# A sparse mixer with its weight slots reordered, its key order reversed and its attention cut into one-bank units

### What is the reference?

```python
kc = compress_blocks(k_cmp, pos_k, w1_k, w2_k)      # 15 compressed keys: windows of 32 tokens, step 16
vc = compress_blocks(v_cmp, pos_v, w1_v, w2_v)
...
sc = einsum('bgrqd,bgcd->bgrqc', qb, kc) * scale + head_bias(dist_c)
p_c = masked_softmax(sc, dist_c >= 0)
o_c = einsum('bgrqc,bgcd->bgrqd', p_c, vc)
...
# with 256 tokens every block of 64 is selected, so both branches see all keys up to t
ss = einsum('bgrqd,bgqkd->bgrqk', qb, kg) * scale + bias_s
o_s = einsum('bgrqk,bgqkd->bgrqd', masked_softmax(ss, mask_s), vg)
sw = einsum('bgrqd,bgkd->bgrqk', qb, kwb) * scale + head_bias(dist_w)
o_w = einsum('bgrqk,bgkd->bgrqd', masked_softmax(sw, mask_w), vwb)
o = gb[..., 0:1] * o_c + gb[..., 1:2] * o_s + gb[..., 2:3] * o_w
...
mo = memory_attention(qm, mem_n, w_kv)              # 4 heads over 256 memory tokens
x = x + concatenate([mix, mo], axis=-1) @ w_out
```

### What does the change do?

The stream order becomes `nsa_a`, `cmp_k`, `cmp_v`, `nsa_b`. The memory attention, the gates, the compression and the compressed scores are issued between the slots of the two projections, and the values' turns at their end. The keys of both branches and the compressed keys are written in reverse order, so that a row of the bias table can be read as it lies; VectorE subtracts scores and bias into SBUF (a negated sum) and takes the minimum, and the flip product is gone. A unit is now one PSUM bank of 512 columns: four heads by 128 keys for the first half of the queries, or two heads by 256 keys for the second. There are twelve of them and four banks. Half of the first two slots of `out1` is added between the last units. At the kernel's start the matrix of ones is made by a memset instead of a load, the first weight slot is asked for before the vectors, the table load of ScalarE waits for nothing, and TensorE runs 20 products of zeros. The silu of the compression is made from an exponent, an add, a reciprocal and a product. The projection's queries are scaled in ScalarE's copy.

```diff
-          ("mem_kv1", 4), ("nsa_in", 12), ("cmp_k", 2), ("cmp_v", 2), ("out1", 6), ("ffn1", 33),
+          ("mem_kv1", 4), ("nsa_a", 6), ("cmp_k", 2), ("cmp_v", 2), ("nsa_b", 6), ("out1", 6), ("ffn1", 33),
...
+        self.banks = (2, 0, 1, 3)
+        kinds = [(g, branch, kind) for g in range(2) for branch in range(2) for kind in ("late0", "late1", "early")]
+        self.units = [self.unit(m, n, *kind) for n, kind in enumerate(kinds)]
+
+    def unit(self, m, n, g, branch, kind):
+
+        ring = n % 4
+        first = kind == "early"
+        at = (g * 4, g * 4 + 4) if first else (g * 4 + 2 * int(kind[-1]), g * 4 + 2 * int(kind[-1]) + 2)
+        half, count, keys = (0, 4, P) if first else (1, 2, S)
+        space = m.WRK[:, self.banks[ring], :]
+        area = lambda x: x[:, ring * 512:(ring + 1) * 512]
+        turned = area(m.SIDE[:, :, :].rearrange("p b t -> p (b t)")).rearrange("p (h k q) -> p h k q", h=count, q=P)
+        return Unit(space=space, view=heads(space, count), prob=heads(area(m.AR[4]), count),
+                    stats=m.tiny[:, 288 + 8 * ring:296 + 8 * ring], scale=1.0,
+                    gate=self.gates[:, half, at[0]:at[1], 1 + branch], turned=turned, group=2 * branch + g, half=half,
+                    bias=self.table[:, at[0]:at[1], P:P + keys], heads=at)
...
+    def add_out(name, u, first, blocks):
+        te.wait_ge(s.split, SLOTS[name][u] + 1)
+        te.wait_ge(s.mix_low, MIXED[name][0] + u + 1)
+        add_down(SLOTS[name][u], lambda kk: [x[:, (first + 2 * u + kk) % 12, :] for x in (m.XH, m.XL)], blocks)
...
-        project(SLOTS["nsa_in"], copied("nsa_in"), "mix1")
-        te.wait_ge(s.copied, COPIED["nsa_in"][1])
...
+        project(SLOTS["nsa_a"], bank_free, "mix1", beside={1: raw_gates, 2: memory_values, 4: mem_scores(0), 5: mem_scores(1)})
+        te.wait_ge(s.copied, a0 + 4)
+        compress(0, 0, SLOTS["cmp_k"][0])
+        compress(0, 1, SLOTS["cmp_k"][1])
+        te.wait_ge(s.copied, a0 + 5)
+        compress(1, 0, SLOTS["cmp_v"][0])
+        mem_turn(0)
+        compress(1, 1, SLOTS["cmp_v"][1])
+        te.wait_ge(s.nsa_gate_exp, 1)
+        turn_hidden(0)
+
+        def bank_free_b(u):
+            if u == 0:
+                return (s.copied, a0 + 6)
+            return (s.cmp_silu, u) if u < 3 else (s.copied, b0 + u - 2)
+
+        def first_beside():
+            mem_half(0)
+            turn_hidden(1)
+
+        def second_beside():
+            mem_turn(1)
+            compressed()
+
+        def third_beside():
+            mem_half(1)
+            compressed_scores()
+
+        def last_beside():
+            te.wait_ge(s.cs_diff, 1)
+            turn_values(0)
...
+        project(SLOTS["nsa_b"], bank_free_b, None, ring=2,
+                beside={0: first_beside, 1: second_beside, 2: third_beside, 4: turn_compressed, 5: last_beside})
+
+        def scores(n):
+            u = w.units[n]
+            g, branch = u.heads[0] // 4, u.group // 2
+            keys = m.PROJ[:, 12 + 2 * branch + g, S - u.keys:S]
+            for h in range(u.count):
+                last = mm(u.view[:, h, :], w.q[:, u.heads[0] + h, u.half * P:(u.half + 1) * P], keys)
+            last.then_inc(s.scored, 1)
...
-        flip = m.c("flip")
-        for a in range(TT2):
-            y0 = 31 + P * (1 - a)
-            mm(w.sc[a], flip, w.table[:, :, y0:y0 + 16 * (NCMP - 1) + 1:16], skip_group_check=True)
-            for h in range(NH):
-                last = mm(w.sc[a][:, h, :], w.q[:, h, a * P:(a + 1) * P], w.kcT[:, h // 4, :], False, True,
-                          skip_group_check=True)
-            last.then_inc(s.cs, 1)
-            te.wait_ge(s.cs_prob, a + 1)
-            for h in range(NH):
-                last = te.transpose(m.WRK[0:NCMP, h // 4, (h % 4) * P:(h % 4 + 1) * P], w.pc[a][:, h, :], ident)
-            last.then_inc(s.cs_turned, 1)
-            te.wait_ge(s.cs_out, a + 1)
...
-            for b in range(2):
-                mm(u.view[:, 2 * b:2 * b + 2, :], flip, w.table[:, g * 4 + 2 * b:g * 4 + 2 * b + 2, y0:y0 + u.keys],
-                   skip_group_check=True)
-            for h in range(4):
-                last = mm(u.view[:, h, :], w.q[:, g * 4 + h, u.half * P:(u.half + 1) * P], w.kvp[:, block, 0:u.keys],
-                          False, True, skip_group_check=True)
-            return last
...
+        units = len(w.units)
+        for n in range(2, units + 3):
+            if n == 3:
+                te.wait_ge(s.vt_out, 2)
+            if n < units:
+                scores(n)
+            if n < units + 2:
+                turn(n - 2)
+            if n >= 3:
+                values(n - 3)
+            if n == units:
+                te.wait_ge(s.heads_out, 1)
+                open_sums(range(2))
+                add_out("out1", 0, 8, range(4))
+            if n == units + 1:
+                add_out("out1", 1, 8, range(4))
...
     te.wait_ge(s.made, 1)
-    te.wait_ge(s.loaded["vec"], 16)
-    te.wait_ge(s.loaded["first_cst"], 16)
+    for _ in range(5):
+        open_sums()
+    te.wait_ge(s.made, 2)
     sum_of_squares("mem0")
     project(SLOTS["mem_kv0"], copied("mem_kv0"), "mem0", {1: lambda: sum_of_squares("mix0")}, release=True)
...
+            if at >= 12 and at < 20:
+                dst = dst[:, :, ::-1]
+            if at < 8:
+                copy(dst, sums, scale=SCALE).then_inc(s.copied, 1)
+            else:
+                copy(dst, sums).then_inc(s.copied, 1)
...
+        def weigh_unit(n):
+            u = w.units[n]
+            ac.wait_ge(s.maxed, base + n + 1)
+            for h in range(u.count):
+                last = ac.activation(u.prob[:, h, :], u.prob[:, h, :], ACT.Exp, bias=u.max[:, h:h + 1], scale=-1.0,
+                                     accum_out=u.total[:, h:h + 1])
+            last.then_inc(s.weighted, 1)
+
+        def turned(n):
+            u = w.units[n]
+            ac.wait_ge(s.turned, base + n + 1)
+            copy(u.turned, u.space.rearrange("p (h k q) -> p h k q", h=u.count, q=P)).then_inc(s.turned_copied, 1)
+
+        weigh_unit(0)
+        weigh_unit(1)
+        values(1)
+        for n in range(2, units + 2):
+            if n < units:
+                weigh_unit(n)
+            turned(n - 2)
+            if n == units - 1:
+                ac.wait_ge(s.heads_out, 1)
+                mix_high(2, 8, w.mixed(m, 2))
+            if n == units:
+                mix_high(3, 8, w.mixed(m, 3))
...
+        def least(n):
+
+            u = w.units[n]
+            ve.wait_ge(s.scored, base + n + 1)
+            ve.scalar_tensor_tensor(u.prob, u.view, -1.0, u.bias, ALU.mult, ALU.subtract).then_inc(*own.up())
             ve.wait_ge(*own.now())
-            ve.tensor_scalar(mx, mx, NEG / 10, None, ALU.max).then_inc(*own.up())
-            ve.wait_ge(*own.now())
-            ve.tensor_tensor(pc, w.sc[a], over_cols(mx, NCMP), ALU.subtract).then_inc(s.cs_diff, 1)
-            ve.wait_ge(s.cs_exp, a + 1)
-            ve.tensor_reduce(tot, pc, AX_X, ALU.add).then_inc(*own.up())
-            ve.wait_ge(*own.now())
-            ve.tensor_scalar(tot, tot, 1e-30, None, ALU.max).then_inc(*own.up())
-            ve.wait_ge(*own.now())
-            ve.reciprocal(tot, tot).then_inc(*own.up())
-            ve.wait_ge(*own.now())
-            ve.tensor_tensor(tot, tot, w.gates[:, a, :, 0], ALU.mult).then_inc(*own.up())
-            ve.wait_ge(*own.now())
-            ve.tensor_tensor(pc, pc, over_cols(tot, NCMP), ALU.mult).then_inc(s.cs_prob, 1)
-
-        def values(u):
-            if u.group in (2, 3):
-                g = u.group % 2
-                ve.wait_ge(s.valued_out, u.group)
-                last = ve.tensor_copy(m.MIX[:, 4 * g:4 * g + 4, :], w.out[:, 4 * g:4 * g + 4, :])
-                if g:
-                    last.then_inc(s.mixed, 1)
-
-        ve.wait_ge(s.cs_sum, 1)
-        attend(w.units, "sparse", values)
+            ve.tensor_reduce(u.max, u.prob, AX_X, ALU.min).then_inc(s.maxed, 1)
+
+        least(0)
+        least(1)
+        divide(w.units[0], base + 1)
+        for n in range(2, units + 1):
+            if n < units:
+                least(n)
+            divide(w.units[n - 1], base + n)
+            if n == 9:
+                ve.wait_ge(s.valued_out, 1)
+                ve.tensor_copy(m.MIX[:, 0:4, :], w.out[:, 0:4, :]).then_inc(s.heads_out, 1)
```

More of the change, by code:

```diff
@@ L90 @@
 INVERSES = 4
-UNITS = columns([("gated", 2), ("sparse", 10), ("latent", 4)])[0]
+UNITS = columns([("memory0", 2), ("memory1", 2), ("sparse", 12), ("latent", 4)])[0]
+SPARSE_AT = (8, 10, 20, 22, 0, 2, 4, 6, 12, 14, 16, 18)
 @dataclass
@@ L373 @@
     half: int
+    bias: bass.AP = None
+    heads: tuple = ()
     @property
@@ L402, in __init__ @@
         self.hid_t = [small[0:30, 384 + n * P:384 + (n + 1) * P] for n in range(2)]
+        self.sigmoid = [small[0:30, 640 + n * P:640 + (n + 1) * P] for n in range(2)]
         self.blk = [m.AR[4][:, n * 1024:n * 1024 + 960] for n in range(2)]
@@ L414, in __init__ @@
```

(176 more changed lines are left out.)

395 lines of the change are left out of this document (214 added, 181 removed).

### What did one profiled run look like?

The page is one execution under the profiler, slowest core; times in us unless marked ns, Lnnn a source line. Parts: engine busy times, 40 slices in busy tenths (PEclk is TensorE's granted clock), DMA queues, the critical chain, the costliest instruction groups (busy, mean ns, idle before and its releaser), DMA issues.

```text
span 2214.3 us, 38028 instructions
## 1 busy us (share of the span) xinstructions
PE 2095.1 (95%) x16460; PEld 2025.9 (91%) x16460; DVE 1419.5 (64%) x2095; ACT 1038.9 (47%) x1602; POOL 146.3 (7%) x230
## 2 busy tenths in 40 slices
PE   7999999999977899999999998858999999999999
PEld 7999999999955899999999998738999899999999
DVE  5786478885523488888778778335666655555454
ACT  5564455455423455564445445234444544555443
POOL 0005001100000001101110110200000000000000
PEclk9999999999968999999999999879999999999999
DMA  6441348874400468868887884304776454444553
GB/s 237 153 153 39 131 189 307 302 262 172 174 36 0 181 231 307 304 225 317 308 300 254 304 303 173 115 0 155 257 257 232 156 184 179 152 153 152 175 187 134
DMA packets 74531, 434.48 MB, mean 196 GB/s; under 512 B 8435, under 2 KB 8579, under 8 KB 34300
## 3 DMA queue, kind: packets, MB, share of 16 engines
q1 hardware_dynamic: 46604, 329.79, 41.0%
q0 software_dynamic: 27472, 100.69, 13.8%
q10 hardware_dynamic: 288, 1.57, 0.2%
HBM read 430.95 MB, written 1.06 MB: 195 GB/s over the span
## 4 chain that ended last, share of the span: by engine, by line
PE 86%; DVE 9%; ACT 3%; DMA 1%; issue 1%; SPq 0%; ACTq 0%; DVEq 0%
PE WRK L481 57%; PE ACC L481 27%; DVE low L1626 2%; DVE AR L1648 1%; ACT AR L1277 1%; DVE PROJ L1812 1%; DVE AR L1790 1%; PE WRK L688 1%; DMA raw<-in_weights 1%; DVE XL L1643 1%; ACT high L1112 0%; ACT AR L1112 0%; ACT PROJ L1112 0%; DVE MRING L1703 0%; DVE tiny L1779 0%
## 5 line engine op out<-in xcount | busy, mean ns | idle before, releaser
L481 PE MATMUL WRK<-XH,high 128*128 128x256 f32 x3320 | 954.5, 287 | 28.4 <-DVE XL L1643 27.5
L481 PE MATMUL WRK<-XL,high 128*128 128x256 f32 x3320 | 946.0, 285 | 0.0
L481 PE MATMUL WRK<-XH,low 128*128 128x256 f32 x3320 | 945.7, 285 | 0.0
L1626 DVE TENSOR_TENSOR low<-raw,high 128x1024 fp32r<-128x1024 f32 x618 | 728.8, 1221 | 279.6 <-ACT high L1112 278.9
L1112 ACT ACTIVATE high<-raw 128x1024 fp32r<-128x1024 f32 x618 | 617.7, 1048 | 263.5 <-DMA raw<-in_weights 161.0
L481 PEld LDWEIGHTS WRK<-XH,high 128*128 128x128 f32 x3320 | 644.3, 194 | 38.1 <-issue 29.6
L481 PEld LDWEIGHTS WRK<-XL,high 128*128 128x128 f32 x3320 | 644.5, 194 | 1.5 <-issue 1.2
L481 PEld LDWEIGHTS WRK<-XH,low 128*128 128x128 f32 x3320 | 643.9, 194 | 0.0
L481 PE MATMUL ACC<-HIDH,high 128*128 128x256 f32 x1232 | 351.0, 285 | 1.1 <-DVE HIDL L1717 1.1
L481 PE MATMUL ACC<-HIDL,high 128*128 128x256 f32 x1232 | 348.6, 283 | 0.0
L481 PE MATMUL ACC<-HIDH,low 128*128 128x256 f32 x1232 | 348.6, 283 | 0.0
(11 more groups left out here) (278 smaller groups left out, 1770.1 us busy)
## 6 DMA issues: line engine op xcount, KB each, us to landing
raw<-in_weights SPq DMA_DIRECT2D x309, 1024.0 KB, 4.9
MRING<-in_wmod POOLq DMA_DIRECT2D x184, 512.0 KB, 5.2
PROJ<-bias_line POOLq DMA_DIRECT2D x1, 1536.0 KB, 8.7
cst<-in_cst SPq DMA_DIRECT2D x1, 1502.5 KB, 15.8
SIDE<-in_mem SPq DMA_DIRECT2D x4, 256.0 KB, 3.8
X<-in_x SPq DMA_DIRECT2D x1, 1024.0 KB, 11.0
SIDE<-in_mem POOLq DMA_DIRECT2D x1, 1024.0 KB, 5.3
SIDE<-in_ctx ACTq DMA_DIRECT2D x1, 1024.0 KB, 4.8
```

Source lines behind the costliest of these rows:

```text
L481: return te.matmul(out, lhsT, rhs, start=start, stop=stop, **kw)
L1626: last = ve.tensor_tensor(m.low[:, n % RAW, cols], m.raw[:, n % RAW, cols], m.high[:, n % HIGH, cols].bitcast(F32), ALU.subtract)
```

### How long did it take before?

| | |
|---|---|
| time, median of 3 runs (lowest to highest) | 2215.74 us (2213.6 to 2215.81) |
| time of the profiled execution | 2215.64 us |
| its span | 2214.3 us |
| PE / PEld busy | 2095.1 us (95%) / 2025.9 us (91%) |
| DVE / ACT busy | 1419.5 us (64%) / 1038.9 us (47%) |
| POOL busy | 146.3 us (7%) |
| mean granted TensorE clock | 0.965 |

### Faster or slower?

Faster: a run takes 3.1% less time than it did.

The changed kernel takes 2144.88 us (median of 4 runs, 2142.59 to 2147.72), the kernel before in the same comparison 2214.67 us. The ratio is 0.9688, with a 95% interval of 0.967 to 0.9706: 69.8 us less.

What follows compares the result with a forecast made beforehand. Latency was taken to bound layer 1's sparse mixer: 15 + 20 + 36 + 9 = 80 us plus 5 us of waits against 146, so 61 us less, perhaps 1 more at the start; predicted 2154 us, range 2138 to 2174.

Steps and rivals of the forecast that it cites:

- Latency sets this stretch, and the low clock stretches what PE work there is.: Layer 1's sparse mixer, between projection and down projection: the chain of waits bounds its 146.2 us, and half clock lengthens TensorE's work.
- The 10 us that the prediction read: Kernel before, 630 to 640 us: TensorE busy 6.4 us of 10 at half clock, taken as evidence of latency.
- The sum: 80 us of work and 5 us of waits: Layer 1's mixer: 15 compression, 20 compressed scores and memory, 36 units, 9 filling and draining, plus 5 waits; 61 us less.
- Compression, memory, compressed scores and the waits beside the projection: Between projection slots: compression about 15 us, compressed scores, memory attention, turns and opening sums about 20, waits 5.
- The units with filling and draining: The twelve 512-column units of the mixer: 36 us, and about 9 us of filling and draining.
- The pace of a unit: Mixer units with four in flight: about 3 us each with small stalls, 36 us for twelve.
- its prices: Work per 512-column unit: about 2.4 us on VectorE, about the same on TensorE at full clock, less on ScalarE.
- filling and draining together: Start and end of the twelve units: about 9 us, part of it under the half slots of the down projection.
- Both bias products of the units leave PE: Mixer units: TensorE no longer runs the two bias products; the wide ones alone took 9.0 us.
- At the start ... may give 1 us.: Kernel start: earlier root table, memset ones and earlier clock warm-up may together give 1 us.
- The warm-up: Kernel start: TensorE's clock warmed up earlier, counted among three edits that together may give 1 us.
- The strongest way to end slower: Rebuilt stretch: half clock throughout and ScalarE and VectorE queues blocking at every slot, some 10 us slower, 2226 us; slower 0.02.

### Why was the prediction right, and which of its steps were off?

Forecast were 2154 us with a range of 2138 to 2174 and a chance of 0.97 of faster. Measured were 2144.88 us, 69.8 us less than before.

**The main cause, as measured.** The change took TensorE's waits out of the sparse mixer, and with them the low clock. The kernel before ran the mixer as chains behind one another: each attention unit's scores, maximum, exponent, division, turn, copy and values, and compression, compressed scores and memory attention as chains of their own. From the mixer's projection to the end of the down projection TensorE was idle 38.3 of 252.1 us; in the changed kernel it is idle 9.6 of 188.5 us. Of the 63.6 us between them, 28.7 are this idle time; an estimate from busy times and clocks gives some 21 us to the clock and some 14 us to work taken off TensorE, the bias products above all.

By place, most of it doesn't lie in the units. Compression, compressed scores and the end of the memory attention took 83.0 us by themselves. Between the slots of the projection they add 33.6 us, and 4.5 us of opening sums (the products of zeros and the compressed values that start the output sums) moved into the units' stretch: some 45 us less. The units took 63.3 us and take 47.4 us now, with their drain and without those opening sums: some 16 us less, or 21 if the last units' values, 4.9 us counted with the memory's end before, go to them. The down projection is 2.8 us shorter. With the memory attention alone put behind the projection, the changed kernel took 2160.1 us (ratio to the kernel before 0.9744 instead of 0.9688), 12 us more: its waits came back there, 6.3 us of idle time in 20.7 us, at a clock of 0.84. The compression and the compressed scores were not moved by themselves; their share is read from the two traces.

The new units, for their part, need the depth. The change issues the scores of a unit three units ahead of the values. With one unit ahead, ScalarE's copies of the turned weights one unit earlier and all else as changed, the kernel took 2201.8 us (ratio 0.9938): 55 us more, and only 14 us are left of the gain. That isn't the depth's share of the 69.8 us. In that kernel VectorE takes the bias and minimum of the next unit ahead of the division of the last, so a round of 7.8 us carries one unit of 512 columns; the kernel before divides first, and its rounds of 15.1 to 16.4 us carried two units, 1536 columns. Its units took 63 us for the same columns, those of the one-ahead kernel 87 us. With the bias alone back on TensorE the changed kernel took 2152.4 us (0.9712), 5 us more by the ratio. These are each worth in the presence of the others and need not add up to 69.8. Two-bank units with more depth weren't tried; the four banks of `WRK` hold no more than two of them.

**"Latency sets this stretch, and the low clock stretches what PE work there is."** Held. The 10 us that the prediction read, at a clock of 0.50, were part of the compressed scores; the units themselves had 0.82. In the kernel before, TensorE was idle 38.3 us of the 146.2 us between the projection and the down projection, and busy the other 107.9 at a clock of 0.50 to 0.83. Filling its waits with products of zeros gave a clock of 1.00 in the units and 10.7 us less, about a sixth of the gain, with the compressed scores still at 0.81. In the changed order with one unit ahead, such fillers gave back 23 of the 55 us: waits cost twice, once as idle time and once as the clock that they bring down. The Trainium skill, on the page "TensorE: Matmul & The Clock Gate", section "What's actually happening", says of this clock that "the default state is throttled, and activity releases the throttle"; the fillers, which do nothing but keep TensorE active and took the units from 0.82 to 1.00, agree.

**The sum: 80 us of work and 5 us of waits in place of the 146 us between the projection and the down projection.** Right to 3 us: with the projection and the down projection `out1` around it the stretch lost 63.6 us, 61 were forecast. Compression, memory, compressed scores and the waits beside the projection were put at 40 us and took 33.6 (516.35 to 619.25 us, less the 69.35 us of bare projection before), and 4.5 us of the opening sums, which were in that term, fell to the next stretch. The units with filling and draining were put at 45 us and took 51.9 us with those sums, 37.7 for the units and the sums and 14.2 for the drain. So both terms were within 3 us like for like. The pace of a unit, 2.7 us, was forecast as about 3, and its prices, 2.4 us each of VectorE and TensorE, came out as 2.2 and 2.3 us (24.2 and 25.5 us busy over eleven units). The drain was mis-sized: 9 us for filling and draining together were forecast, and it took 14.2 us alone, of which TensorE works 9.6, a part of that for `out1`. The forecast time was 9 us above the measured one; the other 6 us of that are the kernel before, 1 us faster in this comparison, the stages after `out1`, 3 us, and 2 us between the difference of the spans and that of the medians.

**"Both bias products of the units leave PE", priced by their busy time.** They were a real gain, but smaller than their rows. Leaving them out of the kernel before gave 8 to 9 us of about 13.5 us busy, with the clock of the units down to 0.75 from 0.82. Putting the bias back on TensorE in the changed kernel cost 5 us by the ratio for 10.2 us of work (0.85 us a unit); some 4.5 us of it fitted into the time for which TensorE had waited.

**"At the start ... may give 1 us."** It gave 1.4 us (the products behind the second norm began at 44.70 instead of 46.07 us). The warm-up did not do what it was counted for: after the products of zeros and the squares TensorE waited 5.1 us, and its dense products began at a clock of 0.50.

**What was left out.** The 3 us after `out1`, where nothing was changed. Small differences in the clock of later stages show there; no run here isolates them.

**"The strongest way to end slower": half clock throughout and queues of ScalarE and VectorE that block at each slot.** It didn't come. The clock of the rebuilt stretch was 0.91 to 1.00 in each part. The blocking is seen at the drain: VectorE's copy of the last heads stands behind the low half of a weight slot, whose high half ScalarE rounds only behind its own copy of the last values. The chain has 4.6 us from the last values to the next product:

```profile
666.59 0.02 ACT MIX L1231
...
667.08 1.06 ACT high L1231
...
668.16 2.36 DVE low L1839 x2
670.52 0.61 DVE MIX L2340
...
671.18 29.12 PE ACC L501 x218
```

Of these 4.6 us, 3.4 are the rounding of a slot that the next product doesn't need. It is what is left of the old waits; another order there wasn't tried.

### What carries over to other kernels?

Count how many units lie between the scores and the values of one unit, and follow the round by the order of each engine's own queue: here an order that looked like two units in flight was a round of one, 7.8 us a unit instead of 2.7, because of what stood first in VectorE's queue. Where TensorE waits in every round, price the waits twice, since its granted clock falls as well; fillers tell the two parts apart (23 and 32 of the 55 us that the missing depth cost here). Small chains that touch little of TensorE go beside a dense stream of products, where they cost their work and not their waits (12 us for the memory attention). Then read from the trace at which place the time was saved: an edit taken back can cost far more than its part of the gain, as the 55 us for the depth did, where the units as a whole gained 16 to 21.

### What did the runs show of the hardware that was not expected?

A warm clock is lost in one wait. At the start the changed kernel runs 20 products of zeros and then the squares. The changed kernel, columns as above:

```profile
5.00:10.00 5.00, 5.00 (x25) 3.54 (x23) 0.00 (x0) 1.84 (x6) 0.00 (x0) 1.00 0.89 338
10.00:16.00 6.00, 0.88 (x5) 0.48 (x3) 3.79 (x6) 3.60 (x6) 0.00 (x0) 0.90 1.02 432
16.00:20.00 4.00, 4.00 (x17) 3.93 (x18) 4.00 (x12) 2.23 (x6) 0.00 (x0) 0.50 1.03 438
20.00:24.00 4.00, 4.00 (x29) 3.98 (x28) 3.33 (x6) 4.00 (x10) 0.00 (x0) 0.79 0.97 347
```

TensorE was busy at 1.00 up to 10 us, did next to nothing until 15.9 us while the first weights landed (10.9 us) and were rounded, and began the projection at 0.50. The kernel before, with no such products, had 0.57 in the first 4 us of its dense projection (19.48 to 23.48) and 1.00 behind them. The changed kernel's first product of the projection began 1.4 us earlier than before (15.93 against 17.38 us), and the sums of the second norm were done 1.4 us earlier (32.22 against 33.59 us): the lead is that of the earlier start, and no time from the warm-up is seen in it. No run here leaves the products of zeros out.

Taking work from TensorE can lower its clock: without the bias products the units of the kernel before ran at 0.75 (645 to 700 us; 0.82 with them), with fillers added at 1.00, and the two kernels ended within 2 us of each other (2207.5 and 2206.0 us).

The waits need not be long. In the changed kernel with one unit ahead TensorE waited 2.5 us in each of eleven rounds for the divided weights and at most 0.7 us for the copied turns, never longer at once, and its clock over that stretch of 86.8 us was 0.60.
